# Routing and the experts' first pair of a mixture-of-experts kernel put into one block

### What is the reference?

```python
xt = rms_norm(x, norm2_w)                                # 512 x 2048
group_logits = xt @ w_group + b_group;  top_group = argmax(group_logits)
expert_logits = (xt @ w_expert + b_expert)[token, top_group]      # 8 of 32
top_p, top_local = top_k(softmax(expert_logits), 2)
gate = group_prob[top_group] * top_p / sum(top_p)
# for each of the 32 experts e, over the tokens that chose it:
hid = silu(xb @ w1[e]) * (xb @ w3[e])                    # w1, w3: 2048 x 512
x[token] += gate * (hid @ w2[e])                         # w2: 512 x 2048
```

### Which lines change?

`route_stage` and `expert_stage` become one block, with no barrier between them. The first pair's rows aren't gathered any more: a product of `x2` (in SBUF) with the first pair's selection matrix gives the transposed rows directly (`pick_x`). These picks stand between the first gate steps on TensorE. VectorE writes only the first of the eight position tables before the first selection, and works out the item lists (`all_items`) after the slots of the second pair; TensorE's product for them (`count_items`) stands ahead of the last up step. SyncE's loads of the first pair, and its first loads for the second, use constant expert numbers. The number of pairs is read by each engine after the first pair. Some tiles of the routing now lie in the space of tiles of the expert stage.

```diff
-def route_stage(nc, s, io, x2, r, tab_pos, tab_val, items, e_raw, e_raw_in, e_pre, e_pre_in):
+def expert_stage(nc, s, io, x2, r, tab_pos, tab_val, items, raw, raw_in, pre, pre_in, y_hi, y_lo):
...
         def _(pool):
...
-            pool.wait_ge(r.slot_done, 1)
-            pool.indirect_dma_start(out=r.xg[:], out_offset=None, in_=io.x2, ...).then_inc(r.rows_in, 16)
+            gather(1)
+            pool.wait_ge(items_done, 1)
+            pool.iota(tok_row[:], [[1, T]], base=-int(BIG), channel_multiplier=0, **fl).then_inc(init, 1)
+            full = full_pairs(pool)
+            with pool.Fori(1, full) as i:
+                pool.wait_ge(xt_mm, i * XR + XR)
+                gather(i + 1)
...
         def _(dve):
...
-            for b in range(BLKS):
+            step(nc.vector.tensor_scalar(tab_pos[:, 0:NE, :], posm[:].rearrange("p t e -> p e t"), -1.0, None, ALU.add))
+            step(nc.vector.tensor_copy(cnt[:], ps[:, 1, 0:NE]))
+            for u in range(2):
+                ins = nc.vector.tensor_tensor(
+                    sel[:, :, HALF[u]], s.slot[:, 0:SLOTS].unsqueeze(1).broadcast_to([P, NT, SLOTS]),
+                    tab_pos[:, u, :].unsqueeze(2).broadcast_to([P, NT, SLOTS]), ALU.is_equal)
+            ins.then_inc(sel_done, 1)
+            for u in range(2):
+                ins = nc.vector.tensor_copy(val[:, :, 3 * u:3 * u + 3], tab_val[:, u])
+            ins.then_inc(val_done, 1)
+            for b in range(1, BLKS):
                 ins = nc.vector.tensor_scalar(tab_pos[:, b * NE:(b + 1) * NE, :], posm[:].rearrange("p t e -> p e t"),
                                               -1.0 - SLOTS * b, None, ALU.add)
             step(ins)
...
             slots_of(nc, dve, r, ps[:, 3, :], 1)
...
             def pair(i, first, final):
...
                 if not final:
+                    if first:
+                        dve.wait_ge(xt_mm, XR)
-                    select(i + 1)
+                    select(i + 1, first)
...
-                if not first:
+                if first:
+                    all_items()
+                else:
                     for t in range(1, NT):
                         add(i, t)
...
-            full = full_pairs(dve)
             pair(0, True, False)
+            full = full_pairs(dve)
...
         def _(pe):
...
-            pe.wait_ge(rows_in, 16)
-            for q in range(XR):
+            def pick_x(q):
                 if q >= 2:
                     pe.wait_ge(xt_done, q - 1)
-                transpose_x(q)
+                for j in range(4):
+                    f = 4 * q + j
+                    for t in range(NT):
+                        mm = nc.tensor.matmul(ps[:, XB + q % 2, j * P:(j + 1) * P], x2[:, t, bass.ds(f, P, step=KT)], sel[:, t, :],
+                                              start=t == 0, stop=t == NT - 1)
+                mm.then_inc(xt_mm, 1)
+
+            def first_table():
+                pe.wait_ge(val_done, 1)
+                for t in range(NT):
+                    mm = nc.tensor.matmul(ps[:, 3, 0:6], sel[:, t, :], val[:, t, :], start=t == 0, stop=t == NT - 1)
+                mm.then_inc(tab_mm, 1)
+
+            def count_items():
+                pe.wait_ge(it_done, 1)
+                for n in range(2):
+                    mm = nc.tensor.matmul(ps[0:1, 2, n * NJ:(n + 1) * NJ], xt[:, n:n + 1], s.ident[0:NJ, 0:NJ], start=True,
+                                          stop=True)
+                mm.then_inc(it_mm, 1)
...
             def pair(i, first, final):
-                pe.wait_ge(xt_done, i * XR + XR)
-                up_or_gate(i, 0, G, first)
+                if first:
+                    pe.wait_ge(sel_done, 1)
+                    pick_x(0)
+                    first_table()
+                    pick_x(1)
+                    for d in range(4):
+                        pe.wait_ge(xt_done, d + 1)
+                        up_or_gate(i, d, G, first)
+                        if d < 2:
+                            pick_x(d + 2)
+                else:
+                    pe.wait_ge(xt_done, i * XR + XR)
+                    up_or_gate(i, 0, G, first)
                 if not final:
                     table(i + 1)
-                for d in range(1, 8):
+                for d in range(4 if first else 1, 8):
+                    if first and d == 7:
+                        count_items()
...
+            pair(0, True, False)
+            pe.wait_ge(items_done, 1)
             full = full_pairs(pe)
-            pair(0, True, False)
...
-            route_stage(nc, s, io, x2, r, tab_pos, tab_val, items, e_raw, e_raw_in, e_pre, e_pre_in)
-            expert_stage(nc, s, io, r, tab_pos, tab_val, items, e_raw, e_raw_in, e_pre, e_pre_in, x2, y_hi, y_lo)
+            expert_stage(nc, s, io, x2, r, tab_pos, tab_val, items, e_raw, e_raw_in, e_pre, e_pre_in, y_hi, y_lo)
```

More of the change, by code:

```diff
@@ L1589, in route_stage @@
         sem = ctx.enter_context(Semaphores(nc))
-        lgT = e_pre[0:NL, E_PRE - 1, 1, 0:T]
-        turned = e_pre[:, E_PRE - 1].rearrange("p n (k t) -> p (n k) t", t=T)[:, 0:4]
+        sel, val = r.sel, r.val
+        mid_t, mid_g, mid_r = sb("e_mid_t", [P, 1]), sb("e_mid_g", [P, 1]), sb("e_mid_r", [P, 1])
+        xg = r.xg
+        xT = sb("e_xT", [P, KT, P])
+        picks_at = nc.sbuf_base
+        act_g = sb("e_act", [P, FE])
+        lists_at = nc.sbuf_base
+        hid = sb("e_hid", [P, FE])
+        hT = sb("e_hT", [P, KC, P])
+        tok_row, selT = sb("e_tok_row", [P, T]), sb("e_selT", [P, T], F32R)
+        warm = sb("e_warm", [P, 1])
+        lgT = pre[0:NL, E_PRE - 1, 1, 0:T]
+        turned = pre[:, E_PRE - 1].rearrange("p n (k t) -> p (n k) t", t=T)[:, 0:4]
         st = [sb(f"r_st{n}", [P, NT]) for n in range(4)]
@@ L1604, in route_stage @@
         M = [sb(f"M{n}", [P, NT, NE]) for n in range(3)]
-        gm = [sb(f"gm{n}", [P, NT, NE]) for n in range(2)]
-        posm = sb("posm", [P, NT, NE])
+        gm = [nc.alloc_sbuf_tensor_at(f"gm{n}", [P, NT, NE], F32, offset=picks_at + 4 * NT * NE * n) for n in range(2)]
+        posm = nc.alloc_sbuf_tensor_at("posm", [P, NT, NE], F32, offset=picks_at + 4 * NT * NE * 2)
         desc = sb("desc", [P, PER])
@@ L1611, in route_stage @@
         NJ = EXTRA + 1
-        xcode, xexp = sb("xcode", [NJ, NX]), sb("xexp", [NJ, NX])
         kk, two = sb("kk", [NJ, 1]), sb("two", [1, NJ // 2])
[L1614 to L1617, removed]
+        picked = nc.alloc_sbuf_tensor_at("picked", [P, NT, NG, PER], F32, offset=picks_at + 4 * NT * NE * 3)[:]
         xt = sb("xt", [NJ, 2])
@@ L1621, in route_stage, with full_pairs, item @@
         itf = sb("itf", [1, 2, N_ITEMS])
-        init, xg_zeroed = sem("r_init"), sem("r_xg_zeroed")
+        xcode, xexp, flag, rank, onesr = (nc.alloc_sbuf_tensor_at(n, [NJ, NX], F32, offset=lists_at + 4 * NX * m) for m, n in enumerate(
+            ("xcode", "xexp", "flag", "rank", "onesr")))
+        fc = (xcode, xexp)
+        r_init, xg_zeroed, items_done = sem("r_init"), sem("r_xg_zeroed"), sem("r_items_done")
         msd, recd, rstdd, tpd, turnd, turnd2 = (sem(n) for n in (
             "r_ms", "r_rec", "r_rstd", "r_tp", "r_turn", "r_turn2"))
-        go, lgm, act_exp, chain = (sem(n) for n in ("r_go", "r_lgm", "r_exp", "r_chain"))
-        m_done, pos_mm, xt_done, xt_mm = sem("m_done"), sem("pos_mm"), sem("r_xt_done"), sem("r_xt_mm")
+        lgm, act_exp, chain = (sem(n) for n in ("r_lgm", "r_exp", "r_chain"))
+        m_done, pos_mm, it_done, it_mm = sem("m_done"), sem("pos_mm"), sem("r_it_done"), sem("r_it_mm")
+        val_done = sem("r_val_done")
+        used = [sem(f"ew_used{n}") for n in range(E_RING)]
+        go, sp_go, init = sem("e_go"), sem("e_sp_go"), sem("e_init")
+        sel_done, tab_mm, slot_done, rows_in = r.sel_done, r.tab_mm, r.slot_done, r.rows_in
+        mid_done, xt_mm, xt_done = sem("e_mid_done"), sem("e_xt_mm"), sem("e_xt_done")
+        silu_done, hid_done, ht_mm, ht_done = (sem(n) for n in ("e_silu", "e_hid_done", "e_ht_mm", "e_ht_done"))
+        hi_done, lo_done, selt_done = sem("e_y_hi_done"), sem("e_y_lo_done"), sem("e_selt_done")
+        sum_mm, added, stored = sem("e_sum_mm"), sem("e_added"), sem("e_stored")
         block = ctx.enter_context(nc.Block())
         ps = s.ps
+        G, U, YB, XB = 0, 1, 2, 6
+        HB, TB = 2, 7
+        XR = KT // 4
+        LAST = ((YB, YB + 2), (XB, G))
+        HALF = (slice(0, SLOTS), slice(SLOTS, P))
+        UP_END, DOWN_END, GATE_END = 7 % E_RING, 11 % E_RING, 3
+        def full_pairs(eng):
+            return eng.value_load(items[0:1, 2, 0:1], min_val=NE // 2 - 1, max_val=N_ITEMS // 2 - 1)
+        def item(eng, row, k, top):
+            return eng.value_load(items[0:1, row, bass.ds(k, 1)], min_val=0, max_val=top)
         @block.sync
@@ L1634, in _ @@
                 for u in range(2):
-                    sp.dma_start(e_raw[:, d, u], pre_view(io, d)[:, u, d % 4 * KC * FE:(d % 4 + 1) * KC * FE]).then_inc(e_raw_in[d], 16)
```

(155 more changed lines are left out.)

105 lines of the change are left out of this document (removed).

### Where does the old version spend its time?

How to read it: one execution, slowest core, us unless ns; L and a number is a source line. 1 busy time by engine, 2 the same in 40 slices (tenths; PEclk the granted TensorE clock), 3 DMA queues, 4 the chain that set the end, 5 groups by cost and what they waited for, 6 DMA issues and landing times. The chain is left out here.

```text
span 2374.0 us, 25829 instructions
## 1 busy us (share of the span) xinstructions
PE 2127.2 (90%) x9822; PEld 1363.8 (57%) x9822; DVE 753.9 (32%) x1151; ACT 539.8 (23%) x938; POOL 168.4 (7%) x167
## 2 busy tenths in 40 slices
PE   6999998999988888968799779999999999999997
PEld 5888885777766776847677533343343333433343
DVE  4221211333335655753222212222222222222223
ACT  4222122434324334342122110011111111111110
POOL 0000000000002232431000000000000000000000
PEclk8999999999998998979899879999999999999999
DMA  5333331233333020141731489999999999999996
GB/s 213 109 116 132 113 134 54 94 102 118 101 126 98 10 97 13 49 122 29 236 124 54 169 332 394 418 415 418 415 418 418 418 421 420 420 421 416 417 416 272
DMA packets 141020, 549.70 MB, mean 232 GB/s; under 512 B 19395, under 2 KB 44070, under 8 KB 89126
## 3 DMA queue, kind: packets, MB, share of 16 engines
q1 hardware_dynamic: 128918, 512.26, 55.4%
q0 software_dynamic: 12048, 36.71, 4.4%
HBM read 526.90 MB, written 30.41 MB: 235 GB/s over the span
## 5 line engine op out<-in xcount | busy, mean ns | idle before, releaser
L2053 PE MATMUL ps<-e_raw,e_xT 128*64 128x512 f32 x2016 | 454.5, 601 | 1.2 <-ACT e_xT L1930 1.2
L2053 PEld LDWEIGHTS ps<-e_raw,e_xT 128*64 128x64 f32 x2016 | 140.9, 139 | 284.2 <-issue 282.5
L2062 PE MATMUL ps<-e_raw,e_hT 128*64 128x512 f32 x1024 | 223.3, 594 | 0.9 <-DVE e_hT L2007 0.9
L1972 DVE TENSOR_TENSOR x<-ps,x 128x2048 f32<-128x2048 f32 x60 | 137.5, 2292 | 225.7 <-PE ps L2082 225.7
L432 PE MATMUL ps<-hT_hi,w_hi 128*128 128x512 f32 x512 | 200.3, 391 | 6.4 <-DVE w_lo L409 6.4
L433 PE MATMUL ps<-hT_lo,w_hi 128*128 128x512 f32 x512 | 200.0, 391 | 0.0
L434 PE MATMUL ps<-hT_hi,w_lo 128*128 128x512 f32 x512 | 199.9, 390 | 0.0
L179 PE MATMUL ps<-hT_hi,f_hi 128*128 128x512 f32 x384 | 158.8, 413 | 2.7 <-PEq L88 2.7
L409 DVE TENSOR_TENSOR w_lo<-w_raw,w_hi 128x2048 fp32r<-128x2048 f32 x32 | 73.2, 2292 | 265.0 <-ACT w_hi L368 265.0
L180 PE MATMUL ps<-hT_lo,f_hi 128*128 128x512 f32 x384 | 153.2, 399 | 0.0
L181 PE MATMUL ps<-hT_hi,f_lo 128*128 128x512 f32 x384 | 152.8, 398 | 0.0
(11 more groups left out here) (328 smaller groups left out, 2791.8 us busy)
## 6 DMA issues: line engine op xcount, KB each, us to landing
e_raw<-in_w SPq DMA_DIRECT2D x380, 1024.0 KB, 11.2
w_raw<-in_w_in SPq DMA_DIRECT2D x32, 1024.0 KB, 5.1
f_raw<-in_w_in SPq DMA_DIRECT2D x48, 512.0 KB, 4.0
o_raw<-in_w_o SPq DMA_DIRECT2D x16, 1024.0 KB, 5.3
proj_scratch<-p_stage POOLq DMA_DIRECT2D x8, 1024.0 KB, 8.7
s_qkv<-proj_scratch SPq DMA_DIRECT2D x8, 768.0 KB, 6.2
proj_scratch<-f_stage SPq DMA_DIRECT2D x12, 512.0 KB, 4.9
d_raw<-proj_scratch SPq DMA_DIRECT2D x8, 768.0 KB, 7.4
```

The lines of the kernel that those rows point to most:

```text
L1972: nc.vector.tensor_tensor(x2[:, t, :], ps[:, YB:YB + 4, :].rearrange("p c n -> p (c n)"), x2[:, t, :], ALU.add).then_inc(added, 1)
L2053: mm = nc.tensor.matmul(ps[HALF[u], bank, :], xT[:, k, HALF[u]], w[:, u, j * FE:(j + 1) * FE], start=k == 0, stop=k == KT - 1)
L2062: mm = nc.tensor.matmul(ps[HALF[u], YB + c, :], hT[:, k, HALF[u]], w[:, u, c * FE:(c + 1) * FE], start=k == 0, stop=k == KC - 1)
```

### How long did it take before?

| | |
|---|---|
| median of 3 runs | 2376.97 us (2376.35 to 2381.61) |
| profiled execution, its own time | 2375.58 us |
| its span | 2374.0 us |
| TensorE (PE) busy | 2127.2 us, 90% |
| VectorE (DVE) busy | 753.9 us, 32% |
| ScalarE (ACT) busy | 539.8 us, 23% |
| GpSimd (POOL) busy | 168.4 us, 7% |
| DMA queue of the weights (q1) | 512.26 MB, 55.4% of 16 engines' span |
| mean granted TensorE clock | 0.941 of full speed |

### What was expected?

TensorE bounds the path: from 1368.1, picks 14.1, gate and up 27.6, two tables about 1.0 each, count product 0.2, half clock 2.3 end gate and up at 1414.3, 5.5 us earlier; 0.5 back. Likeliest 2372 us, range 2366 to 2378.

### What happened to the run time?

New time over old: 1.0033, so close to no change.

The change makes the kernel slower by a third of a per cent: 2382.16 us median of 11 runs against 2375.76 us for the kernel before on the same chip, ratio 1.0033 with a 95% interval of 1.0022 to 1.0043. Of the 11 runs eight lie between 2379.9 and 2382.8 us and three between 2390.5 and 2392.7, the three with a mean granted clock of 0.939 to 0.941 where the eight have 0.944 to 0.946. The profiled execution of the change took 2381.8 us, its span is 2380.3 us, 6.3 us more than before.

A forecast was written before the change was run, and what follows sets the result against it.

The forecast's parts named there:

- 128 of them cost 14.1 us, 3.5 us a pick: First pair, TensorE: four picks, 128 float32 product instructions at 0.11 us each, were to add 14.1 us.
- The half clock: TensorE at half clock for some microseconds of dense work from the picks on: 2.3 us extra, as before the change.
- a clock that doesn't rise during the picks: Slower case: picks take 28 us, two gates between them 7 us longer, about 2391 us; chance of slower 0.13.
- The start of the picks: Selection ready at 1368.1 instead of 1369.2: one position table instead of eight saves about 1.3 us, counts cost 0.2.
- The pairs' number read by VectorE after the first pair: Between the first two pairs, VectorE's read of the number of pairs is on the path: 0.5 us back.
- Later pairs unchanged: The fifteen later pairs stay as they were, paced by TensorE, so the first pair's 5 us should reach the end.

### Why was the prediction wrong?

The forecast was 2372 us, a gain of 5, from one block without a barrier and from picks that replace the first pair's gather. Measured were 2382.16 us, slower by 0.33%, outside the range of 2366 to 2378.

**The main cause is the picks' length.** The step that failed is the term "128 of them cost 14.1 us, 3.5 us a pick". That term counted the instructions rightly (four picks of 16 float32 products, two instructions each) and took their price, 0.11 us an instruction, from float32 products of the same 128 by 128 size in the delta stage, whose operands lie side by side. The picks read `x2` at a step of 16 floats and cost 0.224 us an instruction, 28.7 us in all, with TensorE never idle around them. The 14.1 us was for the work at the full clock, and 2.3 us more stood in the sum for the half clock, 16.4 together; the miss is 12.3 us, and gate and up ended 12.4 us later than forecast (1426.7 for 1414.3). With the columns taken side by side and nothing else changed (the first pair's features then come in another order) the picks took 18.0 us and the kernel 2370.33 us, 11.8 less than the change, and it was faster than before (ratio 0.9969, interval 0.9955 to 0.9983).

**What about the step costs.** Picks at steps of 1, 2, 4 and 8 floats took 3.77, 3.98, 7.66 and 7.77 us in one kernel (the last partly at half clock, but with the pace of the step of 16 once at the full clock), and with `x2` streamed instead of stationary the step of 16 cost the same 7.2 us a pick. At the full clock a step of 2 is nearly free, and from four floats on the cost is full; a step of 3, or another type, wasn't run. The Trainium skill says this on its page SBUF — State Buffer, section Specifications (TRN2): lines of 16 bytes, at least two hits in each for full bandwidth. The traces agree: 3.98 us with two floats wanted in every 16 bytes, 7.66 us with one. The forecast had no such mechanism, in its sum or in its range, and no row of an ordinary float32 product of the expert stage could have given its price, since none there reads at such a step.

**A misleading neighbour.** The transposes of gathered rows read at the same step of 16 and aren't slow. The kernel before, timeline of the weight loads of four of them at the full clock:

```profile
1422.77 0.52 PEld L2037 LDWEIGHTS ps<-ident,e_xg 128*128 128x128 f32 x4 [0.51 <-ACT e_xT L1930]
```

Four loads in 0.52 us, with a median of 196 ns each over all 256, give (0.52 - 0.196) / 3 = 0.11 us from one to the next. A transpose is one instruction where a float32 product is two, and why it escapes isn't shown here.

**The half clock**, forecast to cost 2.3 us: it cost next to nothing in the change, since the first pick, at half clock for more than half of its time, took 7.28 us and the later ones at the full clock 7.08 to 7.20. Only with the columns side by side did it show: 6.77 us for the first pick against 3.67 for the second, 3.1 us. The one way to a slower time that the forecast described, a clock that doesn't rise during the picks, didn't happen: the granted clock averaged 0.65 from 1371 to 1373 and was 1.00 after that, and the gate steps between the picks took 3.58 us each. That its figure for the picks, 28 us, comes close to the measured 28.7 is luck.

**The start of the picks**, forecast for 1368.1: 1367.76, the single position table and the counts costing 0.28 + 0.20 us. Right.

**The pairs' number read by VectorE after the first pair**, forecast to cost 0.5 us. TensorE's wait at the second pair's table, in the timeline of the kernel after and then of the kernel before:

```profile
1451.91 1.87 PE L2018 MATMUL ps<-e_val,e_sel 128*128 128x6 f32 x8 [4.30 <-DVE e_sel L1920]
1444.77 1.87 PE L2031 MATMUL ps<-e_val,e_sel 128*128 128x6 f32 x8 [3.97 <-DVE e_sel L1961]
```

4.30 us against 3.97: about 0.3 us, once (the third pair's wait in the kernel after is 3.93). **Later pairs unchanged**: right, 953.6 us from the end of the first pair's up steps to the end, 954.1 before, so a shift of the first pair does reach the end.

**What the forecast didn't separate.** It priced barrier, gather and picks in one sum. Run apart, with one block but the rows still gathered, the kernel took 2368.39 us (ratio to before 0.9959, interval 0.9941 to 0.9976), 13.8 us less than the change. From the selection's end to the first gate the gather way takes about 17.2 us (1368.0 to 1385.23, table, gather, transposes and copies). In its place the picks and their table take 29.5 us of TensorE, or 18.8 with side by side columns. At the forecast's own prices they would have taken 17.4 (14.1, 2.3 for the half clock, 1.0 for the table), level with the gather: the gain that the forecast expected lay in the rest of the change, and the picks could add nothing to it. The measured times with side by side columns and with the gather, 2370.33 and 2368.39 us, have overlapping intervals against the kernel before. In the traces, from the selection's end to the end of gate and up, the gather way takes 46.9 us and the picks with side by side columns 48.2.

### What carries over to other kernels?

A price for a matmul is taken from a row with the same step between elements on both sides, not only of the same size and type: here a step of 4 floats or more doubled a 128 by 128 float32 product at the full clock (at a step of 16 on either side), while transposes at a step of 16 weren't slowed. The same pace at 0.50 and at 1.00 was the hint that something other than TensorE's clock set it. When one change does two things, each gets its own sum: work on a saturated TensorE in place of a transfer of 8.6 us must be shorter than that transfer and the idle time around it. And parts of a change that can stand without each other are worth a run each: here the rest of the change was a gain, 0.9959 of the time before, and the picks turned it into a loss.

### What did the runs show of the hardware that was not expected?

- A float32 product of 128 by 128 with one operand at a step of 4, 8 or 16 floats takes 0.22 to 0.24 us an instruction at 2.4 GHz, and at a step of 16 about as much at 1.2 GHz; at steps of 1 and 2 it is 0.12 us at 2.4 GHz and 0.21 us at 1.2 GHz (step 1).
- A step of 16 floats on the stationary side lengthens the weight load (192 to 312 ns), on the streamed side the matmul (275 to 394 ns), and the pace is the same.
- Float32 transposes with the stationary operand at a step of 16 floats stand 0.11 us apart at 2.4 GHz.
- TensorE was fully busy from the start of the picks in each kernel, and yet the clock rose at different times after it. In the change (picks from 1367.8) it averaged 0.65 from 1371 to 1373; with the sides swapped (picks from 1367.9, the same step of 16) it was 0.50 there and averaged 0.84 from 1373 to 1375; with side by side columns (picks from 1369.7) it was still 0.50 from 1373 to 1375 and averaged 0.79 from 1375 to 1377. The step alone doesn't explain this.
